# Table products and last half gates moved to later places around an attention stage

**Trace summary.** How to read it: one execution, slowest core, us unless ns; L and a number is a source line. 1 busy time by engine, 2 the same in 40 slices (tenths; PEclk the granted TensorE clock), 3 DMA queues, 4 the chain that set the end, 5 groups by cost and what they waited for, 6 DMA issues and landing times.

```text
span 2660.7 us, 57759 instructions
## 1 busy us (share of the span) xinstructions
PE 2577.1 (97%) x21894; PEld 2517.3 (95%) x21894; DVE 1944.2 (73%) x3972; ACT 1184.0 (45%) x1738; POOL 107.6 (4%) x64
## 2 busy tenths in 40 slices
PE   8899999999999999999999999999999998999999
PEld 7789999999999999999999999999999998778999
DVE  6679986667886787789966668966876547666663
ACT  4455554444444434455544443544334334444442
POOL 0024000000000000051000000000000000000000
PEclk9999999999999999999999999999999998999999
DMA  5334445555345554544355554355544453623454
GB/s 214 113 127 154 148 142 182 183 188 183 135 141 189 182 186 160 185 151 166 111 183 188 182 190 166 107 186 190 182 150 151 173 169 134 137 97 136 165 183 151
DMA packets 120708, 429.55 MB, mean 161 GB/s; under 512 B 14690, under 2 KB 16738, under 8 KB 120176
## 3 DMA queue, kind: packets, MB, share of 16 engines
q1 hardware_dynamic: 118464, 420.65, 45.6%
q0 software_dynamic: 2096, 6.93, 1.4%
HBM read 423.79 MB, written 3.74 MB: 161 GB/s over the span
## 4 chain that ended last, share of the span: by engine, by line
PE 87%; DVE 8%; ACT 2%; DMA 2%; issue 1%; DVEq 0%; ACTq 0%
PE work L440 16%; PE work L441 16%; PE work L442 16%; PE acc L440 10%; PE acc L441 10%; PE acc L442 10%; PE work L739 5%; DVE ring_lo L434 2%; DMA ring<-in_gate_in 2%; PE work L545 1%; PE work L904 1%; DVE arena L1707 1%; DVE rstd L1291 1%; ACT ring_hi L428 0%; PE work L876 0%
## 5 line engine op out<-in xcount | busy, mean ns | idle before, releaser
L434 DVE TENSOR_TENSOR ring_lo<-ring,ring_hi 128x1024 fp32r<-128x1024 f32 (+1 forms) x759 | 921.2, 1217 | 497.1 <-ACT ring_hi L428 495.0
L428 ACT ACTIVATE ring_hi<-ring 128x1024 fp32r<-128x1024 f32 (+1 forms) x799 | 830.8, 1051 | 503.4 <-PE acc L442 383.2
L440 PE MATMUL work<-normed_hi,ring_hi 128*128 128x256 f32 (+1 forms) x3344 | 961.0, 287 | 33.5 <-DVE normed_lo L1301 19.8
L441 PE MATMUL work<-normed_lo,ring_hi 128*128 128x256 f32 (+1 forms) x3344 | 951.4, 285 | 0.0
L442 PE MATMUL work<-normed_hi,ring_lo 128*128 128x256 f32 (+1 forms) x3344 | 944.0, 282 | 0.0
L440 PEld LDWEIGHTS work<-normed_hi,ring_hi 128*128 128x128 f32 x3344 | 639.6, 191 | 39.8 <-issue 22.1
L441 PEld LDWEIGHTS work<-normed_lo,ring_hi 128*128 128x128 f32 x3344 | 635.4, 190 | 0.6
L442 PEld LDWEIGHTS work<-normed_hi,ring_lo 128*128 128x128 f32 x3344 | 635.6, 190 | 0.0
L441 PE MATMUL acc<-weighed,ring_hi 128*128 128x256 f32 x2048 | 575.5, 281 | 0.0
L440 PE MATMUL acc<-weighed,ring_hi 128*128 128x256 f32 x2048 | 575.1, 281 | 0.0
L442 PE MATMUL acc<-weighed,ring_lo 128*128 128x256 f32 x2048 | 574.9, 281 | 0.0
(11 more groups left out here) (216 smaller groups left out, 2431.2 us busy)
## 6 DMA issues: line engine op xcount, KB each, us to landing
ring<-in_u SPq DMA_DIRECT2D x256, 512.0 KB, 3.2
ring<-in_v SPq DMA_DIRECT2D x256, 512.0 KB, 3.2
ring<-in_ffn_in SPq DMA_DIRECT2D x88, 512.0 KB, 3.2
ring<-in_query SPq DMA_DIRECT2D x32, 512.0 KB, 3.2
ring<-in_ffn_out SPq DMA_DIRECT2D x32, 512.0 KB, 4.5
ring<-in_even_in SPq DMA_DIRECT2D x28, 512.0 KB, 4.2
ring<-in_odd_in SPq DMA_DIRECT2D x24, 512.0 KB, 3.2
ring<-in_mix_in SPq DMA_DIRECT2D x19, 512.0 KB, 3.2
```

Of the source, the lines that this page charges most:

```text
L428: act.activation(ring_hi[:, n % RING, 0:width], ring[:, n % RING, 0:width], ACT.Copy).then_inc(hi_ready, 1)
L434: eng.tensor_tensor(ring_lo[:, n % RING, 0:width], ring[:, n % RING, 0:width], ring_hi[:, n % RING, 0:width].bitcast(F32), ALU.subtract).t ...
L440: pe.matmul(out, w_hi, hi, start=start, stop=False, **more)
L441: pe.matmul(out, w_hi, lo, start=False, stop=False, **more)
```

**Starting point.**

- time, median of 3: 2663.63 us (2662.47 to 2663.67)
- the profiled execution: 2662.47 us, span 2660.7 us
- TensorE busy: 2577.1 us, 97%
- VectorE busy: 1944.2 us, 73%
- ScalarE busy: 1184.0 us, 45%
- GpSimd busy: 107.6 us, 4%
- granted TensorE clock, mean: 0.986
- mix, attention and branch stages: about 2210 to 2460 us of the span

**Task.**

```python
def token_mixer(h, rel_bias_table, w_in, forget_bias, ...):
    proj = h @ w_in
    qa, ka, va, fa, qb, kb, vb, ga, gb = jnp.split(proj, idx, axis=-1)
    ...
    log_f = jax.nn.log_sigmoid(fa.astype(jnp.float32) + forget_bias.astype(jnp.float32))
    ...
    o_fox = fox_attention(qa, ka, va, log_f)
    o_swa = swa_attention(qb, kb, vb, swa_sinks, rel_bias_table)
    y = jax.nn.sigmoid(ga) * (o_fox @ w_branch_fox) + jax.nn.sigmoid(gb) * (o_swa @ w_branch_swa)
    return y @ w_out

def swa_attention(q, k, v, sinks, rel_bias_table):
    ...
    bias_band = table[t5_bucket(d_band)]...
    s_band = jnp.einsum(...) * scale + bias_band[None]
    ...
```

**Modification.** Four edits. The two table matmuls, with VectorE's copies, move from behind projection 10 to behind the last value product, ahead of `turnf`; the wait for the second set of constants moves to `forget`, and making the two parts of the forget sum moves from `swaval` to `turnf`. The half gates of units 28 to 31 move from behind the scores to behind the turns of those units. The branch products are in plain order: (0, 1) comes ahead of (1, 0). ScalarE splits the next ring slot right behind the exponential of unit u in place of behind the turn copy of unit u - 3, VectorE does its part at even in place of odd units, and the first pair of sigmoids is done behind the turn copies of units 30 and 31.

```diff
@@ -86,9 +86,7 @@
     MIX_ITEMS += [("proj", _j), ("mean", _j - 2)]
     if _j == 7:
         MIX_ITEMS += [("val", 0), ("lastval", 0)]
-    if _j == 10:
-        MIX_ITEMS += [("table", 0), ("table", 1)]
-MIX_ITEMS += [("mean", QK2 - 2), ("val", 1), ("mean", QK2 - 1), ("forget", 0), ("lastval", 1), ("swaval", 0), ("turnf", 0)]
+MIX_ITEMS += [("mean", QK2 - 2), ("val", 1), ("mean", QK2 - 1), ("forget", 0), ("lastval", 1), ("swaval", 0), ("table", 0), ("table", 1), ("turnf", 0)]
 MIX_IN = [j for kind, j0 in MIX_ITEMS for j in {"proj": [j0], "val": [QK2 + 2 * j0, QK2 + 2 * j0 + 1], "swaval": [QK2 + 4]}.get(kind, [])]
 ATT_ITEMS = attention_items(2 * FOXH * NT)
 UNITS = 2 * FOXH * NT
@@ -799,6 +797,7 @@
                     cols = XS if j < 4 or 8 <= j < 12 else ALL
                     width = cols.stop - cols.start
                     if kind == "forget":
+                        pe.wait_ge(const2_in, 16 * 7)
                         wait_bank(pe, w)
                         for k in range(K):
                             mm = pe.matmul(work[0:FOXH, w % 4, 0:TA], w_forget[:, k, :], normed[:, k, ALL], start=(k == 0), stop=(k == K - 1))
@@ -828,7 +827,6 @@
                             mm = pe.transpose(work[:, w % 4, t * FOXH:(t + 1) * FOXH], forget[0:FOXH, 0, META + t * P:META + (t + 1) * P], ident[0:FOXH, 0:FOXH])
                         mm.then_inc(bank_done[w % 4], 1)
                     else:
-                        pe.wait_ge(const2_in, 16 * 7)
                         wait_bank(pe, w)
                         lo, hi = ((0, DX), (DX, DTAB))[j]
                         pe.matmul(work[0:FOXH, w % 4, 0:hi - lo], table[0:NB + 1, :], onehot[0:NB + 1, lo:hi], start=True, stop=True).then_inc(bank_done[w % 4], 1)
@@ -879,7 +877,8 @@
                             for x in range(2):
                                 mm = pe.matmul(work[:, w % 4, 0:keys], neg_parts[0:FOXH, h, :], forget_two[0:FOXH, x, 0:keys], start=False, stop=(x == 1))
                         mm.then_inc(bank_done[w % 4], 1)
-                        half_gate(u // 16, u % 16)
+                        if u < UNITS - 4:
+                            half_gate(u // 16, u % 16)
                     elif kind == "turn":
                         wait_bank(pe, w)
                         pe.wait_ge(probs_ready, n_before + u + 1)
@@ -887,6 +886,8 @@
                             lo, hi = b * P, min((b + 1) * P, keys)
                             mm = pe.transpose(work[0:hi - lo, w % 4, b * P:(b + 1) * P], scores2[:, u % 4, lo:hi], ident)
                         mm.then_inc(bank_done[w % 4], 1)
+                        if u >= UNITS - 4:
+                            half_gate(u // 16, u % 16)
                     else:
                         fox, h = u < FOXH, u % FOXH
                         if u == 2 * FOXH - 1:
@@ -906,8 +907,10 @@
                         mm.then_inc(bank_done[w % 4], 1)
 
             def branch():
-                for c, x in [(1, 0), (0, 1), (1, 1)] + [(c, x) for c in range(2, K) for x in range(2)]:
-                    branch_item(c, x)
+                for c in range(K):
+                    for x in range(2):
+                        if c or x:
+                            branch_item(c, x)
 
             pe.wait_ge(const_in, 16)
             norm(0, XS)
@@ -1012,11 +1015,9 @@
                         act.wait_ge(scores_ready, n_before + u + 1)
                         row = scores[:, u % 4, 0:width_of(u)]
                         act.activation(row, row, ACT.Exp, bias=small[:, 8 + u % 4:9 + u % 4], accum_out=small[:, 12 + u % 4:13 + u % 4]).then_inc(exp_ready, 1)
-                        if u < 3:
-                            beside(u)
+                        beside(u)
                     elif kind == "turn":
                         turn_copy(w, u, i)
-                        beside(u + 3)
 
             def moba():
                 w0 = W0["moba"]
@@ -1190,12 +1191,12 @@
                     elif kind == "lastval":
                         empty(w, val2[0:META, 2 * j:2 * j + 2, 2, :], work[0:META, w % 4, 0:S].rearrange("p (h d) -> p h d", h=2))
                     elif kind == "swaval":
-                        act.wait_ge(forget_ready, 1)
-                        act.activation(forget_two[0:FOXH, 0, :], forget[0:FOXH, 0, :], ACT.Copy).then_inc(forget_hi, 1)
                         act.wait_ge(*done(w))
                         act.activation(val2[:, 4, 0:2, :], work[:, w % 4, 0:S].rearrange("p (t d) -> p t d", t=2), ACT.Copy)
                         act.activation(val2[0:META, 4, 2, :], work[0:META, w % 4, S:S + P], ACT.Copy).then_inc(bank_free[w % 4], 1)
                     elif kind == "turnf":
+                        act.wait_ge(forget_ready, 1)
+                        act.activation(forget_two[0:FOXH, 0, :], forget[0:FOXH, 0, :], ACT.Copy).then_inc(forget_hi, 1)
                         empty(w, forget_col, work[:, w % 4, 0:NT * FOXH].rearrange("p (t h) -> p t h", t=NT))
 
             def hold_gates(b):
@@ -1217,8 +1218,7 @@
                 w0 = W0["att"]
 
                 def beside(u):
-                    if u < UNITS:
-                        split_to(SLOT0["gates"] + u // 2)
+                    split_to(SLOT0["gates"] + u // 2)
                     if u < 20 and u % 4 == 0 and u:
                         hold_gates(u // 4 - 1)
 
@@ -1229,9 +1229,11 @@
                     act.wait_ge(*done(w))
                     act.activation(prob2[:, h % 2, 0:t + 1, t, :], work[:, w % 4, 0:(t + 1) * P].rearrange("p (b q) -> p b q", q=P), ACT.Copy)
                     act.activation(prob2[0:META, h % 2, t + 1, t, :], work[0:META, w % 4, (t + 1) * P:(t + 2) * P], ACT.Copy).then_inc(bank_free[w % 4], 1)
+                    if u >= UNITS - 2:
+                        finish_gates(0, u - (UNITS - 2))
 
                 softmax(ATT_ITEMS, w0, "att", scores2, HEADS * NT, lambda u: META + P * (u % NT + 1) + (0 if u < FOXH * NT else 1), turn_copy, beside)
-                for b in range(4):
+                for b in range(1, 4):
                     for x in range(2):
                         finish_gates(b, x)
 
@@ -1697,7 +1699,7 @@
                         step()
 
                         dve.tensor_tensor_scan(forget[0:FOXH, 0, :], forget[0:FOXH, 6, :], forget[0:FOXH, 7, :], 0.0, ALU.add, ALU.add).then_inc(forget_ready, 1)
-                    elif kind == "swaval":
+                    elif kind == "turnf":
                         dve.wait_ge(forget_hi, 1)
                         dve.tensor_tensor(forget_two[0:FOXH, 1, :], forget[0:FOXH, 0, :], forget_two[0:FOXH, 0, :].bitcast(F32), ALU.subtract).then_inc(forget_lo, 1)
                     elif kind == "mean":
@@ -1734,7 +1736,7 @@
 
                 dve.wait_ge(*freed(W0["mix"] + MIX_ITEMS.index(("turnf", 0))))
                 soft_rows(ATT_ITEMS, "att", scores2, HEADS * NT, term, lambda u: META + P * (u % NT + 1), lambda u: u >= FOXH * NT, out,
-                          lambda u: split_to(SLOT0["gates"] + (u - 1) // 2))
+                          lambda u: split_to(SLOT0["gates"] + u // 2))
 
             def branch():
                 for c in range(K):
```

**Estimate beforehand.** TensorE was taken as the bound, kept busy only while score rows come free, which from unit 16 need the bias. 2663.6 + 10 - 2 - 0.8 = 2671; predicted 2671.0 us, range 2661.5 to 2676.

**After the run.** The kernel now needs 0.54% more time.

| | before | after |
|---|---|---|
| median | 2663.63 us (2662.47 to 2664.29) | 2677.22 us (2676.30 to 2680.53) |
| ratio | | 1.0054 (95%: 1.0042 to 1.0066) |
| profiled execution | 2662.47 us, span 2660.7 us | 2681.35 us, span 2679.6 us |

What follows compares the result with a forecast made beforehand.

Steps and rivals of the forecast that it cites:

- the 17 us of slack: Before the change, bias read back at about 2334 us and first used at about 2351, so 17 us of slack.
- The time at which the bias lands: Table store starts at about 2296 us, 31 us later; 69 us for store and read-back kept, so bias at 2365.
- The stall: TensorE at the turn of unit 14, needing score 16's bank: about 9 us, plus 1 for slower matmuls and refill.
- The mix stage: Stage ahead of attention: a gain of up to 0.8 us where VectorE's table copies went away.
- The end of attention: Last turns: four half gates of 1.5 us fill TensorE's waits, against branch-item wait and sigmoid table load; net gain 2 us.

**Why the forecast had the direction right and the size too small.**

**The main cause.** The kernel takes 13.6 us longer, and moving the tables alone, with the forget parts, costs 13.4. The bias is stored to DRAM and read back, 67 us from the store's issue (2297.80) to the first use (2365.03). The store now starts 33 us later (30 counted from the memset ahead of this stage), which the 17 us of slack between landing and first use don't cover. With the store of that kernel cut to half, so that half of the bias rows are wrong and it lands earlier, the loss falls from 13.4 to 4.2 us, and TensorE's stall at unit 16, the first that adds the bias, is gone: 9.2 us are the late bias. With the two parts of the forget sum made ahead of the table copies as well, 0.6 us are left, with an interval that includes zero: 3.6 us are the late forget parts.

**The time at which the bias lands: right to 3 us.** The forecast put 1.3 us of matmuls and 1.0 us of copies at the end of the projections, kept 69 us for store and read-back, and named 2365 us; the first use was at 2365.03, in an execution that entered this part 3 us later than the one of before. Counted from the memset it came 157.3 us on, and the forecast meant 160.2, so that the two numbers agree is luck. The store took 56.8 us from issue to landing against 57.9 before, although it ran at another place.

**The stall: the size about right, the path wrong.** Forecast were 9 us of stall and 1 of slower matmuls and refill. In the trace of the changed kernel TensorE's part up to value product 6 (probabilities of a head times its values) is 7.6 us longer and the part behind it 3.6, together 11.2; by the times of the kernels with late tables alone and with half the store it is 9.2. The forecast let TensorE go on until the turn (transpose of the probabilities) of unit 14, which needs the bank of score 16. It stopped one item earlier, ahead of value product 6: ScalarE's program has the exponential of unit 16 ahead of the turn copy of unit 13, so ScalarE stood still first. Between the first row with bias (2365.03) and TensorE's restart (2368.26) lie 3.2 us of maximum, exponential, ring split, gate copy and turn copy, for which the forecast had nothing but its 1 us of refill. So the total came near because errors cancelled: the bias came earlier than forecast, and the restart and the matmuls behind it cost more. The clock was at 0.50 behind the stall. The Trainium skill, page "TensorE: Matmul & The Clock Gate", section "Wait — 56ns, not 53.3ns?", puts the starts of back-to-back matmuls of N columns N / 1.2 GHz apart at the lower clock. For 256 columns that is an estimate of 213 ns, and the trace agrees, with 0.21 us there and 0.12 us at full clock.

**The mix stage: the step that failed most.** A gain of up to 0.8 us was forecast, because VectorE's table copies left their place in this stage; nothing was put down for the place that they went to, which is a worse one. The first scores need the low part of the forget sum, which the change makes behind the table copies, and those wait for the late table matmuls. In the changed kernel this part came at 2297.49, and TensorE waited 0.94 us for it ahead of its first score. A wait of 1 us cost 3.6, since the granted clock then was 0.50 for 8 us, over matmuls that TensorE does without a pause, where the kernel before has 0.67 and 0.90 in its two stretches of 4 us. With the forget parts made ahead of the table copies again, in the kernel with late tables and half the store, the wait was gone and the clock was 1.00 from 2298 us on. These 3.6 us are a difference of two medians whose intervals overlap; the trace of the changed kernel itself has 3.2 us more up to score 2. So this term is +3.6 in place of -0.8, 4.4 of the 6.2 us that were missing in 2671.

**The end of attention: no gain where 2 us were forecast.** The forecast was a net gain of 2 us from four half gates (each half of a gate projection, TensorE work that needs nothing of the attention) put into waits of 0.77 and 1.45 us. It looked at the waits where the half gates arrive and not at the place that they leave. Half gates moved alone gave 2665.5 against 2663.0 us, with an interval (0.9998 to 1.0017) that shows no gain and reaches a loss of 4.5 us: TensorE has one unit of attention work every 0.9 us there and ScalarE and VectorE can't follow, so it waits 1.36 us, its clock falls to 0.50 for 6 us, and the part from the score of unit 28 to the last value product takes 23.3 in place of 20.3 us. In the trace of the whole change this part lost 4.7 us and the branch products behind it, whose sigmoids start earlier, won back 3.6. By the times, all three other edits together add 0.2 us to the 13.4 of the tables alone, which is within the noise: the gain is missing, and a loss is not shown. What the branch order and the early sigmoids do each by themselves was not tried.

**What the forecast didn't see.** The edits don't add up. All but the tables cost 10.3 us, the tables alone 13.4, and all together 13.6. With early tables the store (57 us) runs while attention starts, and a gate load takes about 22 us. The earlier splits (ScalarE's rounding of a weight slot) make ScalarE wait for such a load ahead of a turn copy, and the part from score 2 to score 16 grows by 7.4 us; the end of attention grows by 6.2 us there as well, and the branch products win back 2.2. In the changed kernel the first of these parts takes 49.0 us. The store runs beside it and a gate load takes 22.7 us there too, but the six loads ahead of the store took 3.2 us in the median, and ScalarE waits for none. That the lead of the weight ring is what helps is read from the traces and was not tried. That the splits are the cause of those 7.4 us rests on the order of ScalarE's instructions in the trace; the splits were not run alone with early tables. With late tables, putting them back gave 2678.5 us, no better than the change.

The forecast of 2671 us with a top of 2676 was 6 us too low. It had the largest term about right and took two small terms for gains: the mix stage is a loss of 3.6 us, and the end of attention shows no gain. In both a short wait of TensorE that the forecast hadn't seen was followed by clock 0.50.

**What to carry to other kernels.**

A producer with a long trip through DRAM is not idle filler: before moving it, take its whole latency (here 67 us) from the first consumer backward, and follow each engine's program order to find which engine stops first. Work that fills a gap is also filling the place that it leaves; check what TensorE has there when it is gone. Edits that move the same transfers can hide or undo each other, so the sum of single runs is no forecast of the whole.

**What was not expected of the hardware.**

A wait of TensorE of 0.94 us, behind light matmuls of 33 and 8 rows, was followed by at least 8 us at half clock, and it took the time up by 3.6 us; without it the clock was back at 1.00 within 5 us of the first score. The store of 2624 KB from 8 partitions took 56.5 to 57.9 us in six kernels and half of it 28.7 and 28.8 us in two, at both places where it ran and with the gate loads beside it: over these two sizes its time goes with its size. A gate load of 512 KB took 3.2 us ahead of this store and 22.7 us beside it.
